# Every second weight load of a transformer block issued by ScalarE instead of SyncE

### Which function is being tuned?

```python
def reference(x, norm_mix_g, w_in, ..., w_ffn_down):
    h = x
    for l in range(DEPTH):
        xn = rms_norm(h, norm_mix_g[l])
        proj = xn @ w_in[l]
        q_a, k_a, v_a, q_b, k_b, v_b, g_a, g_b = jnp.split(proj, offsets, axis=-1)
        o_a = mixer_a(q_a, k_a, v_a, q_norm_a[l], k_norm_a[l], sink_a[l], t5_bias)
        o_b = mixer_b(q_b, k_b, v_b, q_norm_b[l], k_norm_b[l], rel_bias_b[l])
        merged = jax.nn.sigmoid(g_a) * (o_a @ w_branch_a[l]) + jax.nn.sigmoid(g_b) * (o_b @ w_branch_b[l])
        h = h + merged @ w_out[l]
        hn = rms_norm(h, norm_ffn_g[l])
        h = h + (jax.nn.silu(hn @ w_ffn_gate[l]) * (hn @ w_ffn_up[l])) @ w_ffn_down[l]
    return h
```

### What was edited?

Of the single units from unit 9 on, the odd ones are now loaded by ScalarE on its own queue, and of the triples every second one; the last three units, which are loaded in halves, stay with SyncE. ScalarE issues such a load inside `split_hi(u)`, after its wait for `unit_used` and ahead of its work on unit u: a single unit six ahead of u, or the triple whose first unit is four ahead of u. That wait is for the same value of `unit_used` as SyncE's was. SyncE skips these loads and issues the others as before.

```diff
--- before.py
+++ after.py
@@ -291,6 +291,12 @@
             number = u + (u - (NU - HALVED))
             return [(slice(0, UNIT // 2), number), (slice(UNIT // 2, UNIT), number + 1)]
 
+        def by_act(u):
+
+            if u in TRIPLES:
+                return (u - TRIPLES[0]) // 3 % 2 == 1
+            return SLOTS <= u < NU - HALVED and u % 2 == 1
+
         def of_own(u):
 
             return u if u < TRIPLES[0] else u - len(TRIPLES)
@@ -368,6 +374,8 @@
             for u in range(NU):
                 if u == BIAS_AT:
                     sp.dma_start(bias[:], bias_in).then_inc(bias_landed, 16)
+                if by_act(u):
+                    continue
                 if u in TRIPLES:
                     if u % 3 == 0:
                         sp.wait_ge(unit_used, u - SLOTS + 3)
@@ -443,9 +451,21 @@
                     ins = A(xs[:, k, XHI:XHI + S], x[:, k, :], ACT.Copy, scale=consts[:, GM + k:GM + k + 1])
                 ins.then_inc(x_hi, 1)
 
+            def load_ahead(u):
+
+                one, three = u + SLOTS - HI_SLOTS, u + SLOTS - HI_SLOTS - 2
+                if one not in TRIPLES and one < NU and by_act(one):
+                    nc.scalar.dma_start(raw_unit(raw, one), w[of_own(one)][:, 0:UNIT]).then_inc(landed[one % SLOTS], 16)
+                if three in TRIPLES and three % 3 == 0 and by_act(three):
+                    place = three % SLOTS
+                    nc.scalar.dma_start(raw[:, place:place + 3, :].rearrange("p u c -> p (u c)"),
+                                        w_triples[(three - TRIPLES[0]) // 3][:, 0:3 * UNIT]).then_inc(
+                                            triple_landed[place // 3], 16)
+
             def split_hi(u):
                 if u >= HI_SLOTS:
                     act.wait_ge(unit_used, u - HI_SLOTS + 1)
+                    load_ahead(u)
                 for cs, n in pieces(u):
                     if u < NU - HALVED:
                         act.wait_ge(*unit_landed(u))
```

### What does the profiler show before the change?

The page is one execution under the profiler, slowest core; times in us unless marked ns, Lnnn a source line. Parts: engine busy times, 40 slices in busy tenths (PEclk is TensorE's granted clock), DMA queues, the critical chain, the costliest instruction groups (busy, mean ns, idle before and its releaser), DMA issues.

```text
span 680.1 us, 6781 instructions; the slowest of 8 cores (673.3 to 680.1 us)
## 1 busy us (share of the span) xinstructions
PE 581.9 (86%) x2578; PEld 445.1 (65%) x2578; DVE 531.0 (78%) x456; ACT 477.4 (70%) x455; POOL 57.0 (8%) x50
## 2 busy tenths in 40 slices
PE   4998998999999998789788887878888778778796
PEld 4986876787876766567566565656565556555474
DVE  3967777788899999888777787777687777777796
ACT  4656667678799999666777666766667766667675
POOL 2403096120000000000001000000000000000000
PEclk9999999999999999989889898897979998978999
DMA  8999999999999999999999999999999999999993
GB/s 257 323 335 341 331 345 332 338 330 330 310 313 315 339 336 342 337 335 334 333 337 329 344 333 340 340 335 341 338 340 333 344 332 340 341 347 329 334 337 132
DMA packets 20336, 222.76 MB, mean 328 GB/s; under 512 B 2256, under 2 KB 2512, under 8 KB 3920
## 3 DMA queue, kind: packets, MB, share of 16 engines
q1 hardware_dynamic: 20304, 222.33, 97.4%
HBM read 222.06 MB, written 0.26 MB: 327 GB/s over the span
## 4 chain that ended last, share of the span: by engine, by line
DMA 39%; PE 29%; DVE 16%; ACT 8%; POOL 4%; issue 4%; ACTq 0%; SPq 0%; POOLq 0%
DMA raw<-w_triples 33%; DVE w_lo L635 14%; PE bank L868 8%; ACT w_hi L454 6%; PE bank L864 6%; DMA raw<-w 5%; PE bank L884 3%; PE bank L885 3%; PE bank L890 3%; POOL bias L428 3%; PE bank L800 2%; PE bank L959 2%; DMA x<-xT 1%; DVE prob L686 1%; POOL row_rs L409 0%
## 5 line engine op out<-in xcount | busy, mean ns | idle before, releaser
L635 DVE TENSOR_TENSOR w_lo<-raw,w_hi 128x2048 fp32r<-128x2048 f32 (+1 forms) x211 | 472.0, 2266 | 115.8 <-ACT w_hi L454 114.4
L454 ACT ACTIVATE w_hi<-raw 128x2048 fp32r<-128x2048 f32 (+1 forms) x211 | 392.3, 1885 | 150.7 <-DMA raw<-w_triples 107.4
L868 PE MATMUL bank<-w_lo,h_in 128*128 128x512 f32 x352 | 109.1, 435 | 24.6 <-DVE w_lo L635 23.6
L864 PE MATMUL bank<-w_hi,h_in 128*128 128x512 f32 x352 | 106.4, 427 | 14.7 <-ACT w_hi L454 12.6
L868 PEld LDWEIGHTS bank<-w_lo,h_in 128*128 128x128 f32 x352 | 68.6, 205 | 56.8 <-DVE w_lo L635 43.4
L864 PEld LDWEIGHTS bank<-w_hi,h_in 128*128 128x128 f32 x352 | 68.2, 204 | 35.1 <-ACT w_hi L454 12.0
L959 PEld LDWEIGHTS bank<-consts,sums 128*128 128x128 f32 x352 | 49.0, 205 | 27.4 <-ACT sums L535 16.4
L959 PE MATMUL bank<-consts,sums 128*128 128x64 f32 x352 | 49.1, 286 | 18.4 <-ACT sums L535 12.5
L868 PE MATMUL bank<-w_lo,xs 128*128 128x512 f32 x192 | 53.8, 402 | 4.4 <-DVE w_lo L635 3.7
L864 PE MATMUL bank<-w_hi,xs 128*128 128x512 f32 x192 | 55.8, 412 | 0.0
L884 PE MATMUL bank<-w_hi,xs 128*128 128x512 f32 (+1 forms) x144 | 54.4, 382 | 0.0
(11 more groups left out here) (111 smaller groups left out, 449.4 us busy)
## 6 DMA issues: line engine op xcount, KB each, us to landing
raw<-w_triples SPq DMA_DIRECT2D x39, 3072.0 KB, 17.1
raw<-w SPq DMA_DIRECT2D x88, 1024.0 KB, 14.9
raw<-w SPq DMA_DIRECT2D x6, 512.0 KB, 16.2
x<-xT SPq DMA_DIRECT2D x4, 512.0 KB, 9.3
bias<-biases SPq DMA_DIRECT2D x1, 1536.0 KB, 19.1
consts<-small SPq DMA_DIRECT2D x1, 278.0 KB, 2.9
out<-outT SPq DMA_DIRECT2D x2, 128.0 KB, 9.2
```

Of the source, the lines that this page charges most:

```text
L454: A(w_hi[:, u % HI_SLOTS, cs], raw_unit(raw, u)[:, cs], ACT.Copy).then_inc(hi_ready, 1)
L635: V.tensor_tensor(raw_unit(w_lo, u)[:, cs], raw_unit(raw, u)[:, cs], w_hi[:, u % HI_SLOTS, cs].bitcast(F32), ALU.subtract).then_inc(lo_rea ...
L864: M(bank[b.acc][:], operand(b, tile0 + q), hi[:, q * COLS:(q + 1) * COLS], start=tile0 + q == 0, stop=False)
L868: ins = M(bank[b.acc][:], operand(b, tile0 + q), lo[:, q * COLS:(q + 1) * COLS], start=False, stop=u == b.last and q == UNIT_KT - 1)
```

### How long did it take before?

| | |
|---|---|
| time, median of 3 runs | 678.39 us (676.62 to 678.81) |
| the profiled execution's own time | 682.1 us |
| its span on the slowest core (core 2) | 680.1 us |
| spans of the 8 cores | 673.3 to 680.1 us |
| TensorE (PE) busy | 581.9 us, 86% |
| VectorE (DVE) busy | 531.0 us, 78% |
| ScalarE (ACT) busy | 477.4 us, 70% |
| DMA, mean rate | 328 GB/s, 222.76 MB |

### What happened to the run time?

Change in run time: +5.7%.

The changed kernel takes 718.48 us (714.83 to 727.06) against 678.39 us. The ratio is 1.0571, with a 95% interval of 1.0549 to 1.0594. The forecast of "slower" held. The forecast time, 684 us, and the top of its range, 702 us, were too low.

The account below looks back on a forecast made before the run. The prediction took the kernel to be bound by weight transfer where the change acts, one queue keeping the 16 DMA engines at 97.4% of the span. It summed 678.4 + 6 = 684.4 us and predicted 684 us, range 666 to 702 us.

Parts of the forecast that it names:

- The late issue: Feed-forward stretch: ScalarE would issue a triple at 420.7, 3.3 us later than SyncE, which issued at once at 417.44.
- The reserve: Feed-forward triples: transfer still queued when a load is issued, keeping engines fed through stalls; falls from 8.4 to 0.9 us.
- the loss per pair: Triple loads: engines run dry at stalls, an estimated 0.3 us lost for each of some 20 pairs, 6 us in all.
- the single units: Single-unit loads: they queue deeper than the triples and lose next to nothing.
- The rival that did not come: DMA engines: two queues overlap packets, mostly winning back the 2.6% not busy, for about 664 us; chance of faster 0.30.

### Why the prediction had the direction right and the size wrong

The direction came out as forecast, but the forecast gave it a chance of 0.49 and a time only 0.9% above the kernel before.

**The main cause.** Two queues in flight split the engines' rate, and a ring of three triples has too little queued transfer to bear it. Every second triple issued on a second queue by GpSimd, 0.48 us in the mean after its slot was free, made the kernel 3.0% slower; with the same loads kept on one queue and held there by 1.04 us in the mean, it was 0.3%. In the changed kernel one load on each queue got 179 and 147 GB/s on core 6, so a load that would have landed first shared with its successor to the end. Landings that came every 8.6 to 9.9 us came 2.8 to 16.6 us apart, slots came free in bunches, and then a lone load was in flight for 118.9 us instead of 62.4 us, with the engines busy for 0.846 of that time. The triples' stretch of core 6 grew from 361.1 to 389.5 us.

This fits two rules of the Trainium skill, "DMA: Bandwidth & Descriptors": by its section "Issuing engines are not separate DMA queues", loads started by different engines run on the same 16 DMA engines and interleave; by its section "Queues, rings and completion order", each DMA engine takes turns between the queues that have work, packet by packet. The trace agrees: 179 and 147 GB/s are near an even split, and their sum of 326 GB/s is no more than the 338 GB/s of the stretch with one queue.

**The late issue.** The prediction read a delay of 3.3 us from one place of the timeline and put it first. The mean over the triples is 1.49 us, up to 9.0 us. Without sharing, 1.04 us of it hardly mattered (0.3%). On top of sharing it does matter: the triples alone, issued by ScalarE, cost 4.15% where GpSimd's nearly prompt issues of the same triples cost 3.0%, and issuing the triples one unit sooner in the changed kernel brought 5.7% down to 3.0%. By the triples' stretch (median of the cores, all on one chip) it is 359.3 us with one queue and held loads, 368.2 us with the changed kernel's triples issued sooner, 374.2 us with GpSimd's issues and 380.8 us with the triples alone issued by ScalarE: sharing with little delay makes 9 to 15 of some 21 us, and the delay on top of it most likely the rest, though the kind of queue and ScalarE's own time for issuing were not separated from it. Both eat the same reserve: a hold of 5.15 us on one queue made the kernel 2.8% slower too.

**The reserve.** The prediction said that the transfer still queued when a load is issued falls from 8.4 us to about 0.9 us, by ScalarE's later issues and by two loads sharing the engines. The runs bear out both causes. But the figure was worked out for a steady state in which every load takes the same 13.9 us to land and each pair of loads repeats the one before. They do not: one triple of ScalarE took 10.4 us, its next one 23.6 us. With so little left, a late landing makes a late issue: on core 6 the slot for unit 138's triple was free at 461.70 us, but ScalarE still waited for the triple of unit 132, which landed at 465.71 us, and issued at 470.40 us. And the sum put at nothing the time from an issue to its first packet, 1.0 to 4.6 us for ScalarE's triples on core 6, more than the 0.9 us it counted on; on one queue that time lies behind the load ahead. No run varied it by itself.

**The step that failed: the loss per pair.** From the reserve of 0.9 us the prediction guessed 0.3 us lost for each pair of triples, 6 us in all, and no row carried that number. Measured on core 6 it is 28.4 us in 39 triples, 1.5 us for each pair (23.5 us between the medians over the cores); the engines stood idle for 22.8 us of the stretch, where it was 0.9 us before. TensorE's idle stretches add to it: after 4.83 us without work, four matmuls took 2.08 us instead of 1.18 us at a granted clock of 0.50, the granted clock of the stretch fell from 0.93 to 0.86, and TensorE was busy for 11 us more. How much of the 28.4 us the clock makes was not separated. And the time is that of the slowest core: spans that lay within 673 to 680 us spread to 688 to 713 us in the execution that took 714.83 us.

**The step that failed: the single units.** They were to lose next to nothing. For 230.9 us against 230.0 us after unit 8 that is right: each 1 MB unit frees its own slot, and four loads or more were in flight for 53% of that stretch. But ScalarE's first loads passed those that SyncE had queued at the start. On core 6 the load of unit 9 landed at 35.6 us, that of unit 8 only at 51.5 us, where one queue had landed them at 46.9 and 42.3 us. ScalarE takes units in order, so TensorE was done with unit 8 at 60.9 us instead of 53.6 us. With the single units alone moved, that loss is there and the triples' stretch is as before.

**The rival that did not come.** Two queues were to overlap packets and win back the 2.6% in which the engines were not busy. While one load was in flight on each queue the rate was 326 GB/s, against 338 GB/s in the triples' stretch with one queue.

### What carries over to other kernels?

Here one queue kept the DMA engines busy and data were used in order; a second queue brought no bandwidth (326 against 338 GB/s) and took away the order of the landings. The ring of three large loads could not bear that (28.4 us), while single units mostly could (0.9 us after unit 8). Before moving an issue, work out the queued transfer that is left when each load is issued, and take a result near zero as a loss of unknown size, to be bounded by runs, not as a small one. An issue in the program of a busy engine is late by whatever that engine is waiting for (8.7 us for unit 138's triple), so if it must be there, put it where the engine arrives before the slot is free.

### What did the runs show of the hardware?

With one load on each queue the split was near even (179 and 147 GB/s over 235.4 us on core 6). With five on SyncE's queue and one on ScalarE's it was 191 and 144 GB/s (35.58 to 40.62 us): a load on an otherwise idle queue got about two fifths of the rate, ahead of everything that was queued on the other. It did not get it at once: ScalarE's first load, issued at 23.62 us, moved its first packet at 27.2 us. GpSimd's queue shared the engines as well; issuing a triple took 0.53 us there and 0.33 us on SyncE and on ScalarE.
